# Gate and up projections of a SwiGLU by one level of Strassen's scheme, with operand sums on VectorE and PSUM banks seeded by copies

### What is the reference?

```python
h = x + concat(pool_mixer(u), dilated_attention(q, k, v)) @ w_out       # u|q|k|v = rms_norm(x) @ w_in
hn = rms_norm(h, g_ffn)
h = h + (silu(hn @ w_gate) * (hn @ w_up)) @ w_down                      # D = 2048, D_FF = 5632
h = h + sigmoid(rms_norm(h, g_ple) @ w_ple_gate) * (p @ w_ple_proj)
y = rms_norm(h, g_final)
```

### Which lines change?

All chunks of a half but the first two (f = 0, 1) are taken in pairs (f, f + 1). With the contraction cut in two (8 of 16 slices of 128) and the tokens in two (512 each), one pair's G, or UP, is a 2x2 block product, and is done with seven products of 8 matmuls each where it took four of 16. There are 21 pairs in each half, for G and for UP: 84 such "quads" in the kernel. For each of them VectorE forms five weight sums of 128x1024 bf16 (three into new buffers, two in place), and once per half five token sums of 128x4096 bf16 (two of them in place in `hn`). Four banks serve a quad, alternately (0, 1, 2, 6) and (3, 4, 5, 7). Partial results go over between banks: ScalarE copies product 4 to SBUF, VectorE adds it to product 3 into another bank, on which product 1 then accumulates; ScalarE copies that bank into a fourth, on which product 6 accumulates; two differences are made on VectorE. Three of the 12 slots hold weight sums and one a fourth `sg` buffer during the feed-forward part, `t21` and `t12` are new, and the load of the next gain (`gbh`), whose place A1 takes, comes after product 1 of the last quad.

```diff
+PRODUCTS = (4, 3, 2, 1, 5, 7, 6)
+EIGHT = FILL / 2
+def quad(t, kind, f, T):
+    q = (t, kind, f)
+    QUADS.append(q)
+    for op, lead in enumerate((8.6, 6.9, 5.2, 4.5, 2.7)):
+        at(T - lead, "WS", *q, op)
+    for m in PRODUCTS:
+        T = fill(T, EIGHT, "P", *q, m)
+    return T
...
-    at(T + 8, "GB", t, 1)
     for part, (f0, f1) in enumerate(PARTS):
-        order = []
-        for f in range(f0, f1):
-            if part == 0 and f < 2:
-                continue
-            order += [(f, s) for s in range(2)]
         if part == 0:
-            order = [(0, 0), (1, 0), (0, 1), (1, 1)] + order
-        for f, s in order:
-            at(T, "G", t, f, s)
-            at(T + FILL + (3.4 if part == 0 and (f, s) == (0, 0) else 0.05), "E", ("G", t, f, s))
-            T += FILL
-            T = fill(T, FILL, "UP", t, f, s)
+            for op, lag in ((5, 1.5), (1, 9.0), (2, 11.5), (7, 14.6), (6, 28.2)):
+                at(T + lag, "AS", t, op)
+            for f, s in ((0, 0), (1, 0), (0, 1), (1, 1)):
+                at(T, "G", t, f, s)
+                at(T + FILL + (3.4 if (f, s) == (0, 0) else 0.05), "E", ("G", t, f, s))
+                T += FILL
+                T = fill(T, FILL, "UP", t, f, s)
+        for f in range(f0 + (2 if part == 0 else 0), f1, 2):
+            for kind in ("G", "UP"):
+                T = quad(t, kind, f, T)
...
+            at(T + 0.5, "GB", t, 1)
+            at(T + 3.0, "TBL", EXPSET)
...
+    if k == "WS":
+        _, t, kind, f, _ = step
+        return [(kind, t, f), (kind, t, f + 1)] + [("WT", t, i) for i in range(3)]
+    if k == "P":
+        _, t, kind, f, m = step
+        own = {4: [f], 2: [f], 3: [f + 1], 5: [f + 1]}.get(m, [])
+        return [(kind, t, x) for x in own] + ([("WT", t, i) for i in range(3)] if m == 6 else []) + (
+            [("SG3", t)] if kind == "G" and m == 6 else [])
...
+        if (part, b, s) == (3, 4, 0):
+            return [("D", t, s, kk) for kk in range(9, 11)] + [("SG3", t)]
         return [("D", t, s, kk) for kk in range(PARTS[part][0] // 4, PARTS[part][1] // 4)]
...
+        elif k == "P":
+            bank_a, bank_d, bank_b, bank_c = ((0, 1, 2, 6), (3, 4, 5, 7))[QUADS.index(s[1:4]) % 2]
+            bank = {4: bank_c, 2: bank_c, 3: bank_b, 5: bank_b, 1: bank_a, 7: bank_a, 6: bank_d}[s[4]]
+            PLACE[s] = (bank, 0, 512)
+            if s[4] in (4, 3):
+                BEFORE[s] = [x[0] for x in held if x[1][0] == bank]
+                held = [x for x in held if x[1][0] != bank] + [(s, PLACE[s])]
+            if s[4] in (3, 1):
+                seed, bank = (("SA" if s[4] == 3 else "SD",) + s[1:4], bank_a if s[4] == 3 else bank_d)
+                PLACE[seed] = (bank, 0, 512)
+                BEFORE[seed] = [x[0] for x in held if x[1][0] == bank]
+                held = [x for x in held if x[1][0] != bank] + [(seed, PLACE[seed])]
...
+        A1 = sb("A1", [128, 8, 512], BF16, TAIL)
+        A2 = sb("A2", [128, 8, 512], BF16, TAIL + 8192)
+        A5 = sb("A5", [128, 8, 512], BF16, SCR)
+        t12 = sb("t12", [128, 512], F32, SCR + 8192)
+        t21 = [sb(f"t21_{i}", [128, 512], F32, R + 24 * K1 + 2048 * i) for i in range(2)]
+        sg3_ = [slots_n[SLOT[("SG3", t)]][:].rearrange("p k n -> p (k n)").bitcast(F32)[:, 0:512] for t in range(2)]
+        def wt(t, n, i):
+            x = 3 * (n % 2) + i
+            flat = slots_n[SLOT[("WT", t, x // 2)]][:].rearrange("p k n -> p (k n)")
+            return flat[:, 1024 * (x % 2):1024 * (x % 2) + 1024].rearrange("p (k n) -> p k n", k=8)
+        def sgq(t, i):
+            return sg[i][:] if i < 3 else sg3_[t]
+        def hq(i, j):
+            return hn[:, 8 * j:8 * j + 8, 4 * i:4 * i + 4, :].rearrange("p k b n -> p k (b n)")
...
+                elif k == "P":
+                    _, t, kind, f, m = s
+                    q = s[1:4]
+                    n = QUADS.index(q)
+                    c1, c2 = (slots_f[SLOT[(kind, t, f + j)]] for j in range(2))
+                    lo, hi = slice(0, 8), slice(8, 16)
+                    if m == 4:
+                        free(s)
+                        pe.wait_ge(w_summed, (q, 4))
+                        for b in range(8):
+                            for hf in range(2):
+                                pe.wait_ge(copied_act, ("HT", t, "F", b, hf))
+                        w_, a_ = c1[:, hi, :], hq(1, 1)
+                    elif m == 3:
+                        free(s)
+                        w_, a_ = c2[:, lo, :], hq(0, 0)
+                    elif m == 2:
+                        pe.wait_ge(parted, (q, "s4"))
+                        pe.wait_ge(h_summed, (t, 2))
+                        w_, a_ = c1[:, lo, :], A2
+                    elif m == 1:
+                        pe.wait_ge(seeded, q)
+                        pe.wait_ge(h_summed, (t, 1))
+                        w_, a_ = wt(t, n, 0), A1
+                    elif m == 5:
+                        pe.wait_ge(h_summed, (t, 5))
+                        w_, a_ = c2[:, hi, :], A5
+                    elif m == 7:
+                        pe.wait_ge(parted, (q, "D"))
+                        pe.wait_ge(h_summed, (t, 7))
+                        w_, a_ = wt(t, n, 2), hq(0, 1)
+                    else:
+                        pe.wait_ge(h_summed, (t, 6))
+                        w_, a_ = wt(t, n, 1), hq(1, 0)
+                    for kk in range(8):
+                        inst = nc.tensor.matmul(psum(s), w_[:, kk, :], a_[:, kk, :],
+                                                start=(m in (4, 3) and kk == 0),
+                                                stop=(m not in (4, 3) and kk == 7), skip_group_check=True)
+                    inst.then_inc(filled.sem, filled.tick(s))
...
+        def part_quad(q, m):
+            t, kind, f = q
+            n = QUADS.index(q)
+            P = ("P",) + q
+            before = QUADS[n - 1] if n else None
+            two_before = QUADS[n - 2] if n > 1 else None
+            if m == 4:
+                act.wait_ge(filled, P + (4,))
+                if two_before is None:
+                    act.wait_ge(filled, ("M", 0, 3))
+                    act.wait_ge(pmix_out[0], 0)
+                    act.wait_ge(pmix_out[1], 1)
+                else:
+                    used_by(act, two_before, 22)
+                if f == 2:
+                    if t == 1:
+                        act.wait_ge(filled, ("LP", 0, 7, 3))
+                    act.wait_ge(filled, ("MT", t, 7, 1))
+                    act.wait_ge(ff_made, (t, 1, 1))
+                    c = ("SG3", t)
+                    if SLOT_BEFORE[c] is not None:
+                        act.wait_ge(filled, ORDER[LASTUSE[SLOT_BEFORE[c]]])
+                nc.scalar.copy(t21[n % 2][:], psum(P + (4,))).then_inc(parted.sem, parted.tick((q, "s4")))
+            elif m == 2:
+                act.wait_ge(filled, P + (2,))
+                act.wait_ge(seeded, q)
+                nc.scalar.copy(t21[n % 2][:], psum(P + (2,))).then_inc(parted.sem, parted.tick((q, "c21")))
+                if kind == "G":
+                    if f > 2:
+                        act.wait_ge(ff_made, (t, f - 2, 1))
+                    nc.scalar.activation(sgq(t, 2), psum(P + (2,)), AF.Silu).then_inc(gated.sem, gated.tick(("G", t, f, 1)))
+            elif m == 1:
+                act.wait_ge(filled, P + (1,))
+                free(("SD",) + q, act)
+                nc.scalar.copy(psum(("SD",) + q), psum(P + (1,))).then_inc(parted.sem, parted.tick((q, "D")))
+            elif m == 5:
+                act.wait_ge(filled, P + (5,))
+                if before is not None:
+                    used_by(act, before, 11)
+                nc.scalar.copy(t12[:], psum(P + (5,))).then_inc(parted.sem, parted.tick((q, "c12")))
+                if kind == "G":
+                    if f > 2:
+                        act.wait_ge(ff_made, (t, f - 1, 0))
+                    nc.scalar.activation(sgq(t, 1), psum(P + (5,)), AF.Silu
+                                         ).then_inc(gated.sem, gated.tick(("G", t, f + 1, 0)))
+            elif kind == "G" and m in (7, 6):
+                i, which, key = (0, 11, ("G", t, f, 0)) if m == 7 else (3, 22, ("G", t, f + 1, 1))
+                act.wait_ge(joined, (q, which))
+                nc.scalar.activation(sgq(t, i), sgq(t, i), AF.Silu).then_inc(gated.sem, gated.tick(key))
+        def used_by(eng, q, which):
+            t, kind, f = q
+            if kind == "G":
+                eng.wait_ge(joined, (q, which))
+            else:
+                eng.wait_ge(ff_made, (t, f, 0) if which == 11 else (t, f + 1, 1))
...
+        def join_quad(q, m):
+            t, kind, f = q
+            n = QUADS.index(q)
+            P = ("P",) + q
+            if m == 3:
+                free(("SA",) + q, dve)
+                dve.wait_ge(filled, P + (3,))
+                dve.wait_ge(parted, (q, "s4"))
```

(134 more changed lines are left out.)

### Where does the old version spend its time?

One profiled execution on the slowest core, in us unless ns is written; L12 is line 12 of the kernel. 1 busy time (PEld: TensorE's weight loads), 2 busy tenths in 40 slices (PEclk: granted clock), 3 DMA queues, 4 the chain that ended last, 5 costly groups with the idle time before them and its releaser, 6 DMA issues.

```text
span 3296.5 us, 39436 instructions; the slowest of 8 cores (3284.4 to 3296.5 us)
## 1 busy us (share of the span) xinstructions
PE 3194.2 (97%) x17008; PEld 1606.4 (49%) x17008; DVE 894.9 (27%) x1579; ACT 715.9 (22%) x1476; POOL 223.0 (7%) x386
## 2 busy tenths in 40 slices
PE   5999999999899999999999999979999999999998
PEld 4777645655345444444444444434444444444443
DVE  3444212222633112112112154521021121121345
ACT  3555213223414000000000143322000000000234
POOL 0000000000110000000000000001000000000000
PEclk9999999999899999999999999989999999999999
DMA  9332522222364444444444534846435435435452
GB/s 226 109 110 84 87 48 44 40 44 38 84 166 88 79 71 83 76 72 80 76 75 78 95 71 103 232 88 120 76 68 84 76 69 85 77 65 89 71 90 102
DMA packets 102781, 289.93 MB, mean 88 GB/s; under 512 B 35536, under 2 KB 39248, under 8 KB 95568
## 3 DMA queue, kind: packets, MB, share of 16 engines
q0 software_dynamic: 54368, 196.27, 35.5%
q1 hardware_dynamic: 41712, 83.61, 7.8%
q10 hardware_dynamic: 6528, 7.54, 0.8%
HBM read 459.31 MB, written 24.31 MB: 147 GB/s over the span
## 4 chain that ended last, share of the span: by engine, by line
PE 70%; DMA 2%; DVE 2%; ACT 1%; issue 1%; POOL 0%; SPq 0%; ACTq 0%; DVEq 0%
PE bank L618 38%; PE bank L637 29%; DMA wn<-wo 1%; PE bank L779 1%; DMA h<-xs 1%; PE bank L825 1%; DVE Tp L1179 0%; ACT xnb L1021 0%; ACT hn L955 0%; DVE pooled L1188 0%; PE bank L771 0%; PE bank L716 0%; DVE yb L1253 0%; ACT L1000 0%; DVE xnb L1253 0%
## 5 line engine op out<-in xcount | busy, mean ns | idle before, releaser
L618 PE MATMUL bank<-hn,wn 128*128 128x512 bf16 x5632 | 1217.5, 379 | 0.0
L618 PEld LDWEIGHTS bank<-hn,wn 128*128 128x128 bf16 x5632 | 550.9, 98 | 663.5
L637 PE MATMUL bank<-wn,ff 128*128 128x512 bf16 x2816 | 611.1, 379 | 0.0
L1078 ACT ACTIVATE sg<-bank 128x512 f32<-128x512 f32 x240 | 143.2, 597 | 1691.5 <-PE bank L618 1579.7
L637 PE MATMUL bank<-wn,hn 128*128 128x512 bf16 x2048 | 470.0, 386 | 25.3 <-DMA wn<-wo 19.0
L637 PEld LDWEIGHTS bank<-wn,ff 128*128 128x128 bf16 x2816 | 275.0, 98 | 329.4
L618 PE MATMUL bank<-xa,wn 128*128 128x512 bf16 (+1 forms) x2304 | 411.6, 336 | 4.0 <-ACT uT L929 2.2
L1287 DVE TENSOR_TENSOR ff<-sg,bank 128x512 bf16<-128x512 f32 x176 | 121.1, 688 | 1081.9 <-PE bank L618 1081.9
L637 PEld LDWEIGHTS bank<-wn,hn 128*128 128x128 bf16 x2048 | 201.2, 99 | 273.4 <-issue 21.2
L618 PEld LDWEIGHTS bank<-xa,wn 128*128 128x128 bf16 x2304 | 223.7, 99 | 159.0 <-issue 10.1
L1270 DVE TENSOR_TENSOR h<-bank,h 128x512 f32<-128x512 f32 x256 | 175.7, 690 | 407.9 <-PE bank L637 407.9
(11 more groups left out here) (98 smaller groups left out, 1644.7 us busy)
## 6 DMA issues: line engine op xcount, KB each, us to landing
wn<-wg POOLq DMA_DIRECT2D x88, 512.0 KB, 6.7
wn<-wu POOLq DMA_DIRECT2D x88, 512.0 KB, 6.9
wn<-wd POOLq DMA_DIRECT2D x88, 512.0 KB, 5.6
xb<-xs SPq DMA_DIRECT2D x32, 1024.0 KB, 5.0
wn<-wi POOLq DMA_DIRECT2D x40, 512.0 KB, 12.4
wn<-wo POOLq DMA_DIRECT2D x32, 512.0 KB, 8.8
wn<-wl POOLq DMA_DIRECT2D x32, 512.0 KB, 9.9
out<-yb SPq DMA_DIRECT2D x16, 1024.0 KB, 4.1
```

The costliest lines, as they stand in the source:

```text
L618: inst = nc.tensor.matmul(dst, lhs(k), rhs(k), start=(k == 0), stop=(k == KC - 1))
L637: inst = nc.tensor.matmul(dst, lhs(k), slots_n[SLOT[c]][:, kk, :], start=(n == 0 and kk == 0 and not begun), stop=(n == len(cs) - 1 and kk ...
L1078: nc.scalar.activation(sg[i % 3][:], psum(f), AF.Silu if f[0] == "G" else AF.Sigmoid).then_inc(gated.sem, gated.tick(f))
```

### How long did it take before?

| | before |
|---|---|
| time, median of 3 runs | 3299.21 us (3297.81 to 3299.57) |
| profiled execution, span of the slowest core | 3296.5 us (cores 3284.4 to 3296.5) |
| PE / DVE / ACT / POOL busy | 3194.2 / 894.9 / 715.9 / 223.0 us |
| mean DMA rate of the core | 88 GB/s |
| stretch 1300 to 1420 us (G and UP): PE / DVE / ACT busy | 120.00 / 11.70 / 10.15 us of 120 |
| stretch 1420 to 1540 us (D): PE / DVE / ACT busy | 120.00 / 25.56 / 3.58 us of 120 |

### Faster or slower?

The edit saved 4.1% of the run time.

| | before | after |
|---|---|---|
| ratio of times, after to before | 1 | 0.959 (95% interval 0.9557 to 0.9622) |
| time, us (before: median of 5; after: the two executions that are used) | 3299.57 | 3153.73 and 3174.34 |
| profiled execution, its time / span of its slowest core | 3296.5 (span) | 3153.73 / 3151.9 |
| PE / DVE / ACT busy, us | 3194.2 / 894.9 / 715.9 | 3046.0 / 1364.3 / 906.2 |
| first feed-forward stage on core 3: start of the first multiplication into `ff` to start of the last D matmul | 1043.6 to 1953.5 = 909.9 us | 1038.0 to 1875.3 = 837.3 us |

What follows compares the result with a forecast made beforehand. TensorE was taken as the only limit where the change acts, with VectorE and ScalarE staying under it. 3299.2 - 145.0 (672 matmuls removed) + 10 (starts and waits) = 3164 us, range 3153 to 3192 us.

Steps and rivals of the forecast that it cites:

- Step 1: G and UP matmuls: TensorE alone is the limit, 215.8 ns a matmul; 672 fewer, all on the path, save 145.0 us.
- Step 2: VectorE in the quads: five weight sums of at most 1.17 us; at worst 10.7 of 12.1 us, under TensorE.
- Step 3: Copies and seeds inside a quad: each has one product, 1.73 us, to hide about 0.9 us of operation and semaphore.
- Step 4: Charges: about 3 us at each half's start, about 4 us over all for waits where quads and D meet.
- The strongest way to the other side: In-order VectorE: worst-price weight sums delay seed and product-4 copy 1.8 us a quad, 151 us, 3305 us; chance of slower 0.02.

### Why was the prediction right?

**The main cause.** The kernel became faster because TensorE, which sets the pace of the feed-forward stage, has 672 matmuls fewer at 0.2158 us, 145 us: the G or the UP projection of a pair of chunks (a quad, 84 in all) takes seven products of 8 matmuls, 56, where it took 64. Each half's feed-forward stage went from 909.9 to 837.3 us, 72.6 us less, and 336 x 0.2158 is 72.5 us. With all of the scheme kept and the eighth product put back alone, the kernel took 3300.10 us against 3298.06 us of the kernel before (ratio 0.9994, 0.9971 to 1.0018), and the stage was back at 909.9 us.

**Step 1, TensorE alone limits the stage, at 0.2158 us a matmul: right.** A quad took 12.09 us after the change, with no idle time of TensorE before any of its matmuls, neither for another engine nor for a weight chunk.

**Step 2, VectorE's extra work fits under TensorE: right, and on the safe side.** VectorE adds halves of weight chunks for every quad (weight sums of 1,024 columns) and halves of the tokens once per half of the kernel (token sums of 4,096 columns). The prediction priced a weight sum at 1.17 us at most, from a broadcast multiplication of 1,536 columns that took 1.76 us, and a token sum at 4.7 us. They took 0.69 and 2.29 us, 1.7 and 2.1 times less, or (2.29 - 0.69) / 3072 = 0.52 ns for each further column.

```profile
L1347 DVE TENSOR_TENSOR wn<-wn,wn 128x1024 bf16<-128x1024 bf16 x252 | 173.1, 687 | 4.3
L1370 DVE TENSOR_TENSOR A<-hn 128x4096 bf16<-128x4096 bf16 x6 | 13.6, 2287 | 9.2 <-ACT hn L1069 9.2
```

The Trainium skill, page "VectorE: DVE Perf Modes", section "What auto-detection actually checks", says that the engine takes two elements a cycle where every tensor is 16-bit with unit steps, and that tensor_tensor goes no higher. With the clock of 0.96 GHz that the same page of the Trainium skill gives for VectorE (section "Specifications"), an estimate of two columns a cycle is 0.521 ns a column. The measured 0.52 ns agrees. Even at the worst price nothing was lost: with the weight sums made by scalar_tensor_tensor, 1.22 us each, the kernel took 3154.32 and 3157.93 us, and the stage 837.4 us.

**Step 3, copies and seeds hide behind one product each: right.** A seed is the partial result that VectorE or ScalarE writes into a bank before a product accumulates on it. VectorE's seed is an operation of 0.70 us that starts 0.20 us after the product that it reads, 0.9 us in all as the prediction had it, with one product of 1.73 us to hide in. With the order of two products exchanged, so that this seed had no product to hide behind, each of the 84 quads lost 0.96 us and the kernel took 3235.39 us.

**Step 4, some 10 us for the starts of the halves and for waits where quads and the D projections meet: too dear.** The traces show none of it. The stage, with its start, all borders and the D projections, shrank by the removed matmuls to within 0.1 us, and TensorE waited for nothing in the quads. Token sums and first weight sums were over before they were needed: in the first half the last of the five weight sums ended at 1063.07 us, 4 us before product 4, the first of the quad, at 1067.03, and the last token sum at 1070.11 us, 7 us before product 6, the last of that quad, which reads it.

```profile
1061.65 1.42 DVE L1347 TENSOR_TENSOR wn<-wn 128x1024 bf16<-128x1024 bf16 x2
...
1067.83 2.28 DVE L1370 TENSOR_TENSOR hn<-hn 128x4096 bf16<-128x4096 bf16 x1
```

That the forecast of 3164 us meets the ratio's 3164 us is luck: the ratio averages 3153.73 and 3174.34 us, which differ by 21 us, and that is no evidence for the 10 us. The terms that the stage's trace bears out give 3299.6 - 145.0 = 3154.6 us, and the profiled execution took 3153.73.

**The strongest way to the other side** was that weight sums at their worst price hold up the seed and the copy of product 4 behind them on the in-order VectorE by 1.8 us a quad, 3305 us. A loss of that kind exists, but the price named was not enough for it, and it strikes elsewhere: what waited was the next quad's first product, on the last weight sum, while the seed stayed on time. Only with 1.59 us from one sum to the next (the slow sum and an extra addition) did the last sum end after the next quad was due. The UP quads then took 1.20 us more, and the kernel 3204.64 us. The same load with the first sum moved ahead of the seed, into time in which VectorE had been idle, took 3157.58 us.

**What stays open.** Between the stages the trace varies from core to core by some 13 us either way of the 145 (core 3 lost 157.9 us of its span, core 5 lost 132.5), in waits on transfers and attention work (on core 3 those for the weights of the output projection were 19.0 us before and 14.5 after). Why they vary is not shown.

### What carries over to other kernels?

Where TensorE has no idle time in a stage and the other engines have much, taking matmuls away paid their full price here, and work on the idle engines was free as long as each result was there when the next product needed it. So don't cost such a scheme by busy shares: for each hand-over compare the end of its instruction (taken from starts, since back-to-back instructions overlap) with the start of the product that needs it, and put one independent product between a result and its consumer. If one engine runs late at a fixed point of every round though its mean load fits, move its first step into its idle time before anything else: in the kernel with the sums of 1.59 us, one number of the plan was worth 47 us.

### What did the runs show of the hardware?

- VectorE instructions of 0.68 us printed duration start 0.60 us apart when the second need not wait for the first, and 0.72 us apart when it waits for the first one's semaphore (1382.77 to 1383.49 us in the run with sums made twice). Sums of printed durations were up to 13% too high for a packed queue, and an estimate from them held 20 us of waits that weren't there.
- A matmul that accumulates on a bank written by ScalarE or VectorE cost what any other did: a quad with two such banks kept to 0.2158 us a matmul.
- A wait row told less than the wait cost: 0.80 us in the row and 0.96 us in the quad's period without a product before the seed; 1.04 and 1.20 us with the late last sum. Take the cost from the period.
- bf16 sums of 1,024 columns took 0.69 us as tensor_tensor and 1.22 us as scalar_tensor_tensor; 4,096 columns took 2.29 us as tensor_tensor.
